# Weight groups 4 to 7 get homes of their own and are split on ScalarE and GpSimd, in a hybrid decoder step on one core

### What is the reference?

```python
xn = rmsnorm(x, ln1_w)
z = xn @ w_in                        # 1024 -> 28 tiles of 128 columns, and 8 gate columns
attn = moba_attention(qa, k_all, v_all, q_start)   # samples: 1024 cached keys each, in 8 pages
h, C, n, m = mlstm_chunkwise(qm, km, vm, i_pre, f_pre, C0, n0, m0)
x = x + concat(attn, gated(h)) @ w_out
x = x + square(relu(rmsnorm(x) @ w_up)) @ w_down
y = rmsnorm(x, lnf_w)
```

### Which lines change?

The high and low parts of groups 4 to 7 get eight places of their own: group 4 at `zT`'s tiles 16 to 19, group 5 at tiles 12 to 15 (both are written late), group 6 at the start of `v_tok` and its neighbour, group 7 behind that. With that:
- ACT makes the four high parts in a row behind the tasks of slot 1, instead of at slots 5 to 8.
- POOL makes the four low parts in a row behind the first four groups' and the last `rsqrt` of the start; DVE makes none of them any more.
- Groups 8 to 11 take the homes of groups 0 to 3, so they wait for a much earlier slot.
- Unit 2 is issued ahead of the first four pages of keys, and unit 3 ahead of the next four.
- The first four `kred` move up by one slot.
- The ones column of `vm_tok`, which now lies in group 7's home, is set later, in POOL's part of `gate` (slot 31), behind a wait for group 7's second half.

```diff
+EXTRA = range(WSLOTS, 2 * WSLOTS)
...
 def split_at(s):
 
-    if s < 2 * WSLOTS + 1:
-        return s - 1 if s > WSLOTS else None
     n = s // 2 + AHEAD
     return n if s % 2 == 0 and 2 * WSLOTS <= n < G_MLP else None
 
 
+def home(g):
+
+    return g if g < 2 * WSLOTS else g % WSLOTS
+
+
+def home_free(g):
+
+    last = g - 2 * WSLOTS if g < 3 * WSLOTS else g - WSLOTS
+    return max(slot_of(last, 0), slot_of(last, 1)) + 1
...
-        at(chunk_slot(n) + 1, ("kred", *divmod(n, 4)))
+        at(chunk_slot(n) + (1 if n >= 4 else 0), ("kred", *divmod(n, 4)))
...
+        W_HI = [w_hi[:, n, :, :] for n in range(WSLOTS)]
+        W_LO = [w_lo[:, n, :, :] for n in range(WSLOTS)]
...
+        for g, at in zip(EXTRA, (z_slot(16), z_slot(12), v_at, v_at + 8192)):
+            W_HI.append(place(f"w_hi_{g}", [P, KT, P], F32R, at=at)[0][:, :, :])
+            W_LO.append(place(f"w_lo_{g}", [P, KT, P], F32R, at=at + 4096)[0][:, :, :])
...
             sp.wait_ge(s_pt_in, 16)
+            unit(2)
             full(sp, "x1", 3)
             sp.wait_ge(s_x_sq_ok, 2)
             for j in range(4, PAGES):
                 page(cache_k, 0, j)
-            unit(2)
+            unit(3)
             full(sp, "xn", 3, 0)
             sp.wait_ge(s_x_sq_ok, NT)
             for j in range(4):
                 page(cache_k, 0, j)
-            unit(3)
...
-        def weight_hi(act, g, slot, r_slot, target):
+        def weight_hi(act, g, r_slot, target):
...
-            if g >= WSLOTS:
-                act.wait_ge(s_half_done, max(slot_of(g - WSLOTS, 0), slot_of(g - WSLOTS, 1)) + 1)
-            side = slot % 2
-            act.activation(w_hi[:, slot, :, :], raw[:, r_slot, :, side * P:(side + 1) * P], ACT.Copy)\
+            if g >= 2 * WSLOTS:
+                act.wait_ge(s_half_done, home_free(g))
+            side = g % 2
+            act.activation(W_HI[home(g)], raw[:, r_slot, :, side * P:(side + 1) * P], ACT.Copy)\
                .then_inc(s_w_hi_ok, 1)
...
                 for name in TASKS[s]:
                     task(*name)
+                if s == 1:
+                    for g in EXTRA:
+                        split(g)
...
-            pool.memset(vm_tok[:, :, MD:MD + 1], 1.0).then_inc(s_vm_ones, 1)
...
             rsqrt(rs[:, 0:2], P, 2).then_inc(s_x_rs_ok, 1)
+            for g in EXTRA:
+                weight_lo(pool, g, g // 2 % 2)
...
                     pool.memset(vs_split[:, :].bitcast(F32), 0.0).then_inc(s_sel_ok, 1)
+                    pool.wait_ge(s_half_done, z_ready(EXTRA[-1]))
+                    pool.memset(vm_tok[:, :, MD:MD + 1], 1.0).then_inc(s_vm_ones, 1)
...
             for s in range(N_HALVES):
                 n = split_at(s)
-                if n is not None and n < 2 * WSLOTS:
-                    if n == WSLOTS:
-                        dve.wait_ge(s_w_lo_ok, WSLOTS)
-                    weight_lo(dve, n, n % WSLOTS, n // 2 % 2)
...
                 if n is not None and 2 * WSLOTS <= n < POOL_LO:
-                    weight_lo(dve, n, n % WSLOTS, n // 2 % 2)
+                    if n == 2 * WSLOTS:
+                        dve.wait_ge(s_w_lo_ok, 2 * WSLOTS)
+                    weight_lo(dve, n, n // 2 % 2)
```

More of the change, by code:

```diff
@@ L896, in _, with three @@
         def _(pe):
-            def three(out, slot, parts, cols, n, k):
+            def three(out, g, parts, cols, n, k):
                 hi, lo = parts
-                pe.matmul(out, w_hi[:, slot, k, :], hi[k][:, cols], start=(n == 0), stop=False)
-                pe.matmul(out, w_hi[:, slot, k, :], lo[k][:, cols], start=False, stop=False)
-                mm = pe.matmul(out, w_lo[:, slot, k, :], hi[k][:, cols], start=False, stop=(n == KT - 1))
+                pe.matmul(out, W_HI[home(g)][:, k, :], hi[k][:, cols], start=(n == 0), stop=False)
+                pe.matmul(out, W_HI[home(g)][:, k, :], lo[k][:, cols], start=False, stop=False)
+                mm = pe.matmul(out, W_LO[home(g)][:, k, :], hi[k][:, cols], start=False, stop=(n == KT - 1))
                 if n == KT - 1:
@@ L928, in half_gemm @@
                         k_ready(k)
-                    three(out, g % WSLOTS, parts, cols, k, k)
+                    three(out, g, parts, cols, k, k)
             def done(mm):
@@ L1290, in first_outputs @@
                                 mixed(k)
-                            three(acc[:, i % 3, 0:width(half)], g % WSLOTS, mix_parts, token_half(half), k, k)
+                            three(acc[:, i % 3, 0:width(half)], g, mix_parts, token_half(half), k, k)
                         if ks[0] and i == 2 * N_IN + 1:
@@ L1477, in weight_hi, with weight_lo @@
                 act.wait_ge(raw_in[r_slot], target)
-            if g >= WSLOTS:
-                act.wait_ge(s_half_done, max(slot_of(g - WSLOTS, 0), slot_of(g - WSLOTS, 1)) + 1)
-            side = slot % 2
-            act.activation(w_hi[:, slot, :, :], raw[:, r_slot, :, side * P:(side + 1) * P], ACT.Copy)\
+            if g >= 2 * WSLOTS:
+                act.wait_ge(s_half_done, home_free(g))
+            side = g % 2
+            act.activation(W_HI[home(g)], raw[:, r_slot, :, side * P:(side + 1) * P], ACT.Copy)\
                .then_inc(s_w_hi_ok, 1)
-        def weight_lo(eng, g, slot, r_slot):
+        def weight_lo(eng, g, r_slot):
             eng.wait_ge(s_w_hi_ok, g + 1)
-            side = slot % 2
-            eng.tensor_tensor(w_lo[:, slot, :, :], raw[:, r_slot, :, side * P:(side + 1) * P],
-                               w_hi[:, slot, :, :].bitcast(F32), ALU.subtract).then_inc(s_w_lo_ok, 1)
+            side = g % 2
+            eng.tensor_tensor(W_LO[home(g)], raw[:, r_slot, :, side * P:(side + 1) * P],
+                               W_HI[home(g)].bitcast(F32), ALU.subtract).then_inc(s_w_lo_ok, 1)
         @block.scalar
@@ L1502, in split @@
             def split(g):
-                weight_hi(act, g, g % WSLOTS, g // 2 % 2, raw_target(g // 2))
+                weight_hi(act, g, g // 2 % 2, raw_target(g // 2))
             act.dma_start(x_s[:, :], x_sample[:, 0, :]).then_inc(x_in[NT], 16)
@@ L1926, in _ @@
                 pool.memset(rows_split[:, :].bitcast(F32), 0.0).then_inc(s_sel_ok, 1)
-            pool.memset(vm_tok[:, :, MD:MD + 1], 1.0).then_inc(s_vm_ones, 1)
-            weight_lo(pool, 0, 0, 0)
+            weight_lo(pool, 0, 0)
             pool.wait_ge(s_x_ms_ok, 2)
@@ L1931, in _ @@
             rsqrt(rs[0:NS, NT:NT + 1], NS, 1).then_inc(s_x_rs_ok, 1)
-            weight_lo(pool, 1, 1, 0)
-            weight_lo(pool, 2, 2, 1)
+            weight_lo(pool, 1, 0)
+            weight_lo(pool, 2, 1)
             pool.wait_ge(s_wg_hi_ok, 2)
@@ L1938, in _ @@
                                ALU.subtract).then_inc(s_wg_lo_ok, 1)
-            weight_lo(pool, 3, 3, 1)
+            weight_lo(pool, 3, 1)
             pool.wait_ge(s_x_ms_ok, 3)
             rsqrt(rs[:, 0:2], P, 2).then_inc(s_x_rs_ok, 1)
+            for g in EXTRA:
+                weight_lo(pool, g, g // 2 % 2)
             def task(name, *a):
@@ L2014, in _ @@
                         pool.wait_ge(s_smp_mix, 2)
-                    weight_lo(pool, n, n % WSLOTS, n // 2 % 2)
+                    weight_lo(pool, n, n // 2 % 2)
                 for name in TASKS[s]:
```

### What does the profiler show before the change?

The page is one execution under the profiler, slowest core; times in us unless marked ns, Lnnn a source line. Parts: engine busy times, 40 slices in busy tenths (PEclk is TensorE's granted clock), DMA queues, the critical chain, the costliest instruction groups (busy, mean ns, idle before and its releaser), DMA issues.

```text
span 708.7 us, 15200 instructions
## 1 busy us (share of the span) xinstructions
PE 687.2 (97%) x5563; PEld 641.0 (90%) x5563; DVE 449.4 (63%) x894; ACT 296.1 (42%) x568; POOL 313.2 (44%) x229
## 2 busy tenths in 40 slices
PE   6999899989999999999999999999999999999996
PEld 6988778969678777899999999999999999999996
DVE  4397989886342537527698685856748577575133
ACT  6252544545453222336545445335344444334222
POOL 6226998923223244244427807044080532606431
PEclk9999999999999999999999999999999999999999
DMA  7727898844665858842302334313133322423103
GB/s 242 239 63 211 275 282 259 258 138 125 210 195 155 280 173 281 154 149 74 106 3 80 114 106 120 121 61 119 59 118 118 93 88 64 158 75 119 60 1 122
DMA packets 88633, 100.41 MB, mean 142 GB/s; under 512 B 5374, under 2 KB 64338, under 8 KB 88570
## 3 DMA queue, kind: packets, MB, share of 16 engines
q1 hardware_dynamic: 74566, 92.91, 42.0%
q10 hardware_dynamic: 14004, 6.67, 4.0%
HBM read 92.92 MB, written 6.64 MB: 140 GB/s over the span
## 4 chain that ended last, share of the span: by engine, by line
PE 77%; DVE 10%; ACT 4%; issue 3%; POOL 3%; DMA 1%; ACTq 0%; SPq 0%; DVEq 0%; POOLq 0%
PE acc L899 6%; PE acc L900 6%; PE acc L901 6%; PE acc L1403 5%; PE acc L1404 5%; PE acc L1402 5%; PE scr L1403 3%; PE scr L1404 3%; PE scr L1402 3%; PE scr L1369 3%; PE scr L1368 3%; PE scr L1370 3%; PE acc L1368 3%; PE acc L1369 3%; PE acc L1370 3%
## 5 line engine op out<-in xcount | busy, mean ns | idle before, releaser
L899 PE MATMUL acc<-act_hi,w_hi 128*128 128x256 f32 (+1 forms) x416 | 122.0, 293 | 1.1 <-DVE zT L2482 1.0
L900 PE MATMUL acc<-act_lo,w_hi 128*128 128x256 f32 (+1 forms) x416 | 117.4, 282 | 0.0
L901 PE MATMUL acc<-act_hi,w_lo 128*128 128x256 f32 (+1 forms) x416 | 117.2, 282 | 0.0
L1998 POOL TENSOR_TENSOR h_lo<-relu,h_hi 128x520 fp32r<-128x520 f32 x32 | 44.2, 1384 | 165.1 <-ACT h_hi L1789 164.7
L1953 POOL TENSOR_TENSOR prod<-kv,Qb 128x1024 f32<-128x1024 f32 x32 | 85.7, 2709 | 34.0 <-DVE S L2184 17.3
L1488 POOL TENSOR_TENSOR w_lo<-raw,w_hi 128x1024 fp32r<-128x1024 f32 x20 | 47.7, 2386 | 98.5 <-ACT w_hi L1481 96.2
L899 PEld LDWEIGHTS acc<-act_hi,w_hi 128*128 128x128 f32 x416 | 78.4, 188 | 7.1 <-issue 5.0
L900 PEld LDWEIGHTS acc<-act_lo,w_hi 128*128 128x128 f32 x416 | 78.5, 189 | 0.0
L901 PEld LDWEIGHTS acc<-act_hi,w_lo 128*128 128x128 f32 x416 | 78.3, 188 | 0.0
L2501 DVE TENSOR_TENSOR xT<-acc,xT 128x260 f32<-128x260 f32 x64 | 26.7, 427 | 48.4 <-PE acc L1404 48.4
L2482 DVE TENSOR_TENSOR zT<-acc,rstd 128x264 f32<-128x264 f32 (+1 forms) x56 | 23.5, 423 | 49.9 <-PE acc L901 46.9
(11 more groups left out here) (422 smaller groups left out, 2306.8 us busy)
## 6 DMA issues: line engine op xcount, KB each, us to landing
kv<-in_cache_k_dram SPq DMA_DIRECT2D x64, 256.0 KB, 3.4
kv<-in_cache_v_dram SPq DMA_DIRECT2D x64, 256.0 KB, 3.1
raw<-in_w_up_dram SPq DMA_DIRECT2D x16, 1024.0 KB, 5.5
raw_d<-in_w_down_dram SPq DMA_DIRECT2D x12, 1024.0 KB, 5.1
raw<-in_w_in_dram SPq DMA_DIRECT2D x14, 512.0 KB, 5.7
raw<-in_w_in_dram SPq DMA_DIRECT2D x7, 1024.0 KB, 7.0
x_tok<-in_x_prompt_dram SPq DMA_DIRECT2D x8, 512.0 KB, 5.5
raw<-in_w_out_dram SPq DMA_DIRECT2D x4, 1024.0 KB, 7.3
```

What stands on the lines that cost most here:

```text
L899: pe.matmul(out, w_hi[:, slot, k, :], hi[k][:, cols], start=(n == 0), stop=False)
L900: pe.matmul(out, w_hi[:, slot, k, :], lo[k][:, cols], start=False, stop=False)
L901: mm = pe.matmul(out, w_lo[:, slot, k, :], hi[k][:, cols], start=False, stop=(n == KT - 1))
L1998: pool.tensor_tensor(h_lo[:, t, :], relu2[:, t % 2, :], h_hi[:, t, :].bitcast(F32), ALU.subtract).then_inc(s_hs_lo, 1)
```

### How fast was the old version?

| what | us |
|---|---|
| median of three executions | 709.81 |
| the profiled execution | 710.4 |
| its span | 708.7 |
| PE busy (97% of the span) | 687.2 |
| DVE busy | 449.4 |
| POOL busy | 313.2 |
| ACT busy | 296.1 |

### Faster or slower?

New time over old: 0.9929, so faster.

The changed kernel took 706.25 us (median of six executions, 704.42 to 707.18), the kernel before 710.88 beside it (six, 709.64 to 711.96): a ratio of 0.9929, 95% interval 0.9914 to 0.9943, or 4.6 us. The forecast was 704.5, the range 702.5 to 707.8. The profiled execution took 707.18, with a span of 705.5 and a mean granted clock of 0.993. In the six the time goes roughly with the mean clock: 707.18 at 0.993, 706.0 and 706.5 at 0.995, 705.68 and 706.61 at 0.997, 704.42 at 0.999. The mean clock is not a clean measure of what is lost, though: here the granted clock is also 0.50 from about 702.5 us to the end of the span, where PE has no matmul left and nothing is lost, and that alone takes 0.002 off the mean.

The account below looks back on a forecast made before the run. PE, busy 97% of the span, was taken as the bound, so only its waits could go: 2.0 + 2.3 + 1.1 = 5.4, taken as 5.3 off 710.4, gave 705.1, and 704.5 as median; range 702.5 to 707.8.

Parts of the forecast that it names:

- Sum: PE's gains at slot 11, at `att_s` and at 90.67 us: 2.0 + 2.3 + 1.1 = 5.4 us, taken as 5.3.
- Low parts off DVE: DVE ahead of slot 8's evacuation: three low parts no longer made there, 3.4 us.
- ACT's wait: DVE's last low part no longer waits for ACT's high part: 1.52 us.
- First `kred` at 52.5, product 2 at 53.8: DVE's first `kred` moves from 57.80 to 52.5 us, POOL's product 2 from 59.18 to 53.8, 5.4 earlier.
- PE: PE's lead: 2.0 us at slot 11, 4.3 after the `att_s` wait, 5.3 to 5.4 after the one at 90.67.
- The 2.28: PE's wait at 74.04 us for DVE's `att_s`, expected to go in full.
- The 1.14: PE's wait at 90.67 us, expected to go nearly in full, 1.1 us.
- POOL's low parts hidden: POOL's four low parts, 9.5 us, end at 36.9 within its idle time before the first product, leaving 3.1 us of cover.
- (a): Only PE's 2.0 us at slots 9 to 11 is won; POOL and DVE do not start 5.4 earlier: 707.8, chance 0.10.
- (b): All seven of PE's waits between 48 and 135 us go: 702.5, chance 0.05.
- (d): Slower: unit 3 lands late, holding ACT's high parts and `qs_tok`; landing at 42 us gives 712.4; chance 0.04.
- (c): POOL's low parts hold DVE's rows up by the 4.9 us they freed: no change, 709.8, chance 0.09.

Follow-up runs that it names:

- lo567_dve: Changed kernel with the low parts of groups 5 to 7 back on DVE, high parts and loads as changed: median 709.22 us, ratio to before 0.9977.
- kred_late: Changed kernel with the first four `kred` one slot later again, as before the change: 706.82 us in one execution.
- lo_dve_early: Changed kernel with the four low parts early on DVE, behind slots 2 and 3, instead of on POOL: 704.92 us in one execution.
- sp_old: Changed kernel with units 2 and 3 loaded behind the key pages again; one execution, no total time given, PE's transpose of `page_max` 1.6 us late.
- fill: Changed kernel with 15 matmuls without use in PE's two waits at slot 32: median 704.88 us, ratio 0.9913.
- mx_33: Changed kernel with the transpose of `page_max` and `own` behind slot 33 instead of 32, `mx_b` behind `ml_k`: median 702.44 us, ratio 0.9879.
- gcols_10: Changed kernel with `gcols` behind slot 10 instead of 9; one execution, no total time given, PE's transpose of `page_max` after 119.71 us, as without the edit.
- again_before: The kernel before, unchanged, run again for ten executions with each one's clock listed: median 711.38 us.
- before_mx33: The kernel before with the transpose of `page_max` and `own` behind slot 33 instead of 32: median 708.09 us, ratio 0.9966.

### Why was the prediction right, and what it lacked?

- *Sum.* 5.3 was forecast. Product 2 and the transpose moved by 5.47 each, and with the waits filled in both kernels the medians differ by 5.35. The sum held for all that stands ahead of the two waits at slot 32.
- *Low parts off DVE*, 3.4: 3.41 (`lo567_dve`). *ACT's wait*, 1.52, and the *`kred`*, 0.4: 2.06 together, 0.44 of it the `kred` (`kred_late`), the rest by subtraction.
- *First `kred` at 52.5, product 2 at 53.8*: 51.47 and 52.84, or 52.34 and 53.71 with the 0.87 of the earlier start added.
- *PE.* `gcols` was to pass 1.14 earlier and passes 1.16 earlier (53.09 - 29.70 less 51.06 - 28.83), with 0.78 of wait left. The 2.28 went in full. The 1.14 went down to 0.15. The 0.48 and 0.55 stayed (0.49 and 0.56). From slot 4's first matmul PE is 2.14 earlier at the `qb` behind slot 11 (29.20 instead of 31.34), 4.47 at the `att_s` that had the 2.28 (39.87, 44.34) and 5.44 at the transpose that had the 1.14 (55.53, 60.97); 2.0, 4.3 and 5.3 to 5.4 were forecast.
- *POOL's low parts hidden.* They end at 34.3 (35.2 with the 0.87 added), not at 36.9: unit 3's high parts start 6.9 us behind its issue at 21.54, where I had allowed 8.7. The cover was 4.83 instead of 3.1, and `lo_dve_early` shows that the place cost nothing. `sp_old` shows that the cover was needed.
- *The rule against the change.* In `sp_old` DVE's rows are slowed beside POOL (0.47 to 1.62 us, 0.69 to 2.77). In the changed kernel POOL's block ends 4 us before DVE's rows, and the move from DVE to POOL won its 3.4 us. The Trainium skill warns in Perfetto Trace Analysis, section Optimizing Scalar/DVE Operations, that GPSIMD and DVE share a port to SBUF; the slowing in `sp_old` agrees with that, though no run here shows that the port is its cause. The rows decided rightly.
- *The number.* 704.5 was forecast and 706.25 measured, 1.75 more. Of that 1.07 is the base: the sum was taken off 709.81, the median of three executions, and the kernel before took 710.88 beside the changed one. The other 0.68 is a gain of 4.63 instead of 5.31, by medians of six that each spread over more than 2 us, and lies within their spread. In the profiled execution the sentence that failed is the one in the first part of the prediction: what is won before 135 us "has nothing behind it that would take it back". The two waits of 1.0 and 0.8 were noted there as idle time that stays; that the clock can fall behind them was not weighed. The fall costs 3.2 us in that execution and next to nothing in the one of 704.42, and PE has no wait longer than about 0.5 behind it to pay with. The kernel before has falls as well. Its profiled ones stand at 54 to 80 us, ahead of the waits at 90 us, which paid for all or much of them, but over its executions it pays too: 711.50 against 709.95, about 1.5 us, where the changed kernel's median is 1.8 above its execution at 0.999. That the change made falls dearer is not shown; what the forecast lacked is that the number it was taken off and the number it was to meet both hang on falls of the clock.

Rivals (a), (b) and (d) are excluded by the positions above; (c) by `lo_dve_early`. That the fall at 150 us comes of PE's idle time there is shown by `fill` and `mx_33`: the nine executions without that idle time spread over 0.5 us in each kernel, the six of the changed kernel over 2.8. Why a fall comes behind the two waits in some executions and not in others is not shown. Of the eight profiles that keep both, three have it (the changed kernel, `kred_late`, `gcols_10`), five have not (before, `again_before`, `lo567_dve`, `lo_dve_early`, `sp_old`). By the Trainium skill, TensorE: Matmul & The Clock Gate, Part 1: The HAM clock gate, the activity is watched in windows that run free: they do not start anew with the kernel. That fits falls that come in one execution and not in the next, as the mean clocks here do; that it is the reason no run here shows.

### What carries over to other kernels?

A full clock in one profile is one execution's: before summing up a gain, look at the mean clock of every execution shown, take the base from more than three, and for each wait of PE that stays ask what a fall behind it would cost and which later wait would pay. Idle time of PE that stood last on this PE-bound path was worth more than its length: 1.8 us of waits and, in the worst profile, 3.2 us of half clock. Another task moved into it bought both, a few matmuls without use the second; in the kernel before such matmuls did not make the times steadier. And here work went from DVE to POOL at no cost into a stretch in which DVE reads PSUM, and at a cost where DVE worked from SBUF to SBUF.

### What did the runs show of the hardware that was not expected?

- The granted clock fell to 0.50 behind idle time of PE of 1.8 us in two pieces, for about 6 us, in the changed kernel's profile, and not behind the same two pieces in that of before, of `lo_dve_early` or of `sp_old`. It also fell behind waits of 1.2 us (`before_mx33`, 52.44, and `lo567_dve`, 52.38), 1.55 (`before_mx33`, 73.41) and 2.28 (`again_before`), and not behind the waits of 1.2 and 2.28 in the profile of before.
- Fifteen small matmuls whose results nobody reads kept the clock at 1.00 in that stretch, and narrowed the executions to 704.65 to 705.17 from 704.42 to 707.18. In the kernel before, 33 of them left a spread of 709.75 to 716.08.
- Beside POOL's back-to-back operations a DVE operation with one tensor as its input, 4x520 elements, was slowed from 0.47 to 1.62 us (`sp_old`). One with two, as the earlier trace rows had it for a low part, went from 0.69 to 2.77.
